# Two-by-two block products of seven instead of eight for 52 blocks of weight columns, and the query decays on VectorE

**Profile.** How to read it: one execution, slowest core, us unless ns; L and a number is a source line. 1 busy time by engine, 2 the same in 40 slices (tenths; PEclk the granted TensorE clock), 3 DMA queues, 4 the chain that set the end, 5 groups by cost and what they waited for, 6 DMA issues and landing times.

```text
span 3370.6 us, 43537 instructions
## 1 busy us (share of the span) xinstructions
PE 3316.9 (98%) x15738; PEld 2733.5 (81%) x15738; DVE 1938.0 (57%) x2454; ACT 1399.8 (42%) x2422; POOL 1471.0 (44%) x996
## 2 busy tenths in 40 slices
PE   8999999999999999999999999999999999999999
PEld 7778888888888887777888888887888888778887
DVE  6666762854444587784375444457745546535455
ACT  6446660544444436764144445545423324112011
POOL 1121114467777730024346777773534435223340
PEclk9999999999999999999999999999999999999999
DMA  5010012322333331111232233332111111111241
GB/s 217 20 44 17 18 41 100 137 100 100 106 107 119 113 141 41 47 47 70 75 137 99 102 125 113 111 115 108 51 50 62 37 62 50 57 44 62 100 149 63
DMA packets 70968, 283.18 MB, mean 84 GB/s; under 512 B 8048, under 2 KB 12656, under 8 KB 61328
## 3 DMA queue, kind: packets, MB, share of 16 engines
q1 hardware_dynamic: 60176, 236.35, 19.9%
q10 hardware_dynamic: 10624, 44.63, 3.6%
HBM read 249.23 MB, written 30.41 MB: 83 GB/s over the span
## 4 chain that ended last, share of the span: by engine, by line
PE 84%; DVE 6%; issue 3%; ACT 3%; POOL 2%; DMA 0%; ACTq 0%; DVEq 0%; SPq 0%; POOLq 0%
PE G L1062 37%; PE AUX L1469 13%; PE G L1532 10%; PE G L1556 4%; PE G L1805 3%; PE G L1301 2%; PE AUX L1684 2%; PE AUX L1582 2%; PE AUX L1363 2%; POOL slot_lo L890 1%; PE AUX L1430 1%; PE AUX L1353 1%; PE G L1184 1%; PE AUX L1343 1%; PE G L1124 1%
## 5 line engine op out<-in xcount | busy, mean ns | idle before, releaser
L1062 PE MATMUL G<-Hhi,whi 128*128 128x512 f32 x1552 | 631.6, 407 | 7.4 <-DVE Hlo L3062 2.8
L841 POOL CAST whi<-wraw 128x1024 fp32r<-128x1024 f32 (+1 forms) x123 | 135.8, 1104 | 1104.1 <-PE G L1062 593.9
L1062 PE MATMUL G<-Hlo,whi 128*128 128x512 f32 x1552 | 605.6, 390 | 0.0
L1062 PE MATMUL G<-Hhi,wlo 128*128 128x512 f32 x1552 | 605.6, 390 | 0.0
L1062 PEld LDWEIGHTS G<-Hhi,whi 128*128 128x128 f32 x1552 | 292.1, 188 | 74.5 <-issue 7.1
L1062 PEld LDWEIGHTS G<-Hlo,whi 128*128 128x128 f32 x1552 | 292.3, 188 | 62.7 <-issue 5.7
L1062 PEld LDWEIGHTS G<-Hhi,wlo 128*128 128x128 f32 x1552 | 291.8, 188 | 61.9
L843 POOL TENSOR_TENSOR wlo<-wraw,whi 128x1024 fp32r<-128x1024 f32 (+1 forms) x123 | 307.0, 2496 | 9.9
L890 POOL TENSOR_TENSOR slot_lo<-raw_even,slot_hi 128x512 fp32r<-128x512 f32 x156 | 207.9, 1333 | 120.1 <-ACT slot_hi L2189 118.5
L890 POOL TENSOR_TENSOR slot_lo<-raw_odd,slot_hi 128x512 fp32r<-128x512 f32 x156 | 204.6, 1315 | 102.8 <-ACT slot_hi L2189 102.8
L3286 DVE TENSOR_TENSOR X<-G,X 128x1024 f32<-128x1024 f32 x120 | 146.7, 1223 | 142.5 <-PE G L1532 142.5
(11 more groups left out here) (547 smaller groups left out, 8083.5 us busy)
## 6 DMA issues: line engine op xcount, KB each, us to landing
wraw<-wjobs SPq DMA_DIRECT2D x148, 512.0 KB, 3.2
b_hi<-operand_tiles SPq DMA_DIRECT2D x60, 512.0 KB, 6.4
b_lo<-operand_tiles SPq DMA_DIRECT2D x60, 512.0 KB, 7.1
raw_even<-up_units SPq DMA_DIRECT2D x14, 1024.0 KB, 4.8
raw_odd<-up_units SPq DMA_DIRECT2D x14, 1024.0 KB, 4.8
raw_even<-down_units SPq DMA_DIRECT2D x12, 1024.0 KB, 4.7
raw_odd<-down_units SPq DMA_DIRECT2D x12, 1024.0 KB, 4.7
mw_raw<-wjobs SPq DMA_DIRECT2D x16, 512.0 KB, 5.0
```

The source lines that it names most:

```text
L841: pool.tensor_copy(whi[:, par, 0:kt], wraw[:, par, 0:kt]).then_inc(w_hi, 1)
L1062: mm = pe.matmul(G[:, par if psum is None else psum, cols], w[:, par, k, :], x[:, k, cols], start=(i == 0 and j == 0), stop=(i == kt - 1 a ...
```

**Old kernel.**

- median of 3 runs: 3370.66 us (3370.11 to 3372.89)
- the profiled execution, its span: 3370.6 us
- PE busy: 3316.9 us (98%)
- DVE, ACT, POOL busy: 1938.0, 1399.8, 1471.0 us (57%, 42%, 44%)
- chain that ended last: PE 84%, DVE 6%, issue 3%, ACT 3%, POOL 2%
- granted TensorE clock, mean: 0.997 of full speed

**Reference program.**

```python
h = x @ w_in                       # x is rms-normed; 1024 x (512+512+1024+1024+16+1024+1024+2048)
q, k, v, gate_a, alpha_low, pool_in, gate_b, merge_logits = split(h)
log_alpha = log_sigmoid(alpha_low @ w_alpha_up + b_alpha) / 16
# per head (4 of 128 keys, 256 values), per chunk of 64 tokens, G = cumsum(log_alpha):
scores[t, s] = sum_d q[t, d] * k[s, d] * exp(-|G[t, d] - G[s, d]|)
o = scores @ v + (q * exp(G)) @ state
state = exp(G_last) * state + (k * exp(G_last - G)).T @ v
y_a = rmsnorm(o) * gla_norm_g * silu(gate_a)
y_b = (trailing_means(pool_in) - pool_in) @ w_pool_grp * pool_scale * silu(gate_b)
g_a, g_b = split(sigmoid(merge_logits + b_merge))
y = (g_a * (y_a @ w_proj_a) + g_b * (y_b @ w_proj_b)) @ w_out
out = layernorm(2 ** 0.25 * x + y)
```

**Change tried.** The 52 jobs become 26 units of two jobs. A unit multiplies a 2x2 of weight blocks (128 outputs by 512 features) with a 2x2 of activation blocks (512 features by 512 tokens) by seven products of sums of blocks (84 matmuls of 128x512) instead of eight (96). The seven activation operands (blocks and sums of blocks) are made once, at the start of the layer; five stay on the chip, and the place of the sixth is refilled from memory during each unit with one of two, for the unit's last product and the next unit's. For each unit GpSimd adds and subtracts weight blocks (four sums of 128x512) and makes the low parts, ScalarE makes the high parts and copies intermediate sums out of PSUM (three or four of 128x512), and VectorE adds and subtracts the products (pair_exit). VectorE also takes over dq. The loop over heads is unrolled, the parts between the steps are set anew (PART_ENDS), and the high and low parts of y_a, for the first projection, are made in the last unit from a copy that went through memory. The core of the diff:

```diff
+UNITS = 5 * KV - 1 + 3 + KV
+GATE_UNIT = UNITS - KV
...
+UNIT_ORDER = (UP_ORDER[1], UP_ORDER[0])
...
+def unit_banks(i):
+
+    return ((0, 2, 1), (3, 2, 1), (0, 2, 3), (1, 2, 3))[i % 4]
...
+PART_ENDS = ((14, 23, 33, 43, 53, 63, 73, 84),) + ((10, 21, 31, 42, 52, 63, 73, 84),) * (KV - 1)
+SPAN_PARTS = (2, 2, 2, 1, 2, 2, 2, 1)
...
+        def pair_operand(name, part, k):
+
+            H = (Hhi, Hlo)[part]
+            if name in ("t1", "t2"):
+                return TX[:, k + (4 if name == "t2" else 0), slice(HALF, S) if (name == "t1") == (part == 0) else slice(0, HALF)]
+            low = name in ("b11", "t3")
+            return H[:, k + (0 if low else 4), slice(0, HALF) if name in ("b11", "b21", "t4") else slice(HALF, S)]
+
+        def streamed_tiles(part):
+
+            return (Hhi, Hlo)[part][:, 4:8, 0:HALF]
...
+            def load_streamed(i):
+
+                sp.wait_ge(m_used, USED + 7 * i + 2)
+                for half in range(2):
+                    ks = slice(2 * half, 2 * half + 2)
+                    for part in range(2):
+                        sp.dma_start(streamed_tiles(part)[:, ks, :].bitcast(F32), operand_tiles[i % 2, part][:, ks, :])\
+                          .then_inc(up_in[half], 16)
...
-            splits(START["gla"] + 2, START["gla"] + 6)
-            with pool.Fori(0, KV) as h:
-                def decayed(step):
-
-                    pool.wait_ge(g_exp, h * (STEPS + 1) + step)
-                    pool.wait_ge(g_w, h * STEPS + min(step, STEPS))
-                    pool.tensor_tensor(dq[:], gq[:], decs[step % 2][:], ALU.mult).then_inc(g_dq, 1)
-
-                def split_ahead(j):
-
-                    split(h * HEAD_JOBS + (START["gla"] + j), h * (HEAD_JOBS // 2) + (START["gla"] + j) // 2, j % 2, True)
-
-                decayed(1)
-                decayed(2)
...
+            total(x11, x11, x12, ALU.subtract)
+            total(x12, x22_, x12, ALU.subtract)
+            split(START["gla"] + 2, START["gla"] // 2 + 1, 0, True)
+            pool.wait_ge(m_sum, T_SUMS + 2)
+            total(x22_, x22_, x11, ALU.add)
+            pool.wait_ge(m_sum, T_SUMS + 3)
+            total(x21, x21, x22_, ALU.subtract)
+            split(START["gla"] + 3, START["gla"] // 2 + 1, 1, True)
...
+            def pair_low(n):
+
+                i, j = n // 7, n % 7
+                name = order_of(i)[j]
+                a11, a12, a21, a22 = (pair_block(i, x) for x in ("a11", "a12", "s3", "a22"))
+                if j == 0:
+                    pool.wait_ge(down_in[i % 2], (PAIRS + i // 2 + 1) * 16)
+                    pool.wait_ge(m_lo, USED + n)
+                    pool.tensor_tensor(pair_s1[:], a21, a22, ALU.add).then_inc(m_sum, 1)
+                    pool.tensor_tensor(a21, a11, a21, ALU.subtract).then_inc(m_sum, 1)
+                pool.wait_ge(m_hi, USED + n + 1)
+                pool.tensor_tensor(cell_lo[n % 3][:], pair_block(i, FACTORS[name][0]), cell_hi[n % 3][:], ALU.subtract)\
+                    .then_inc(m_lo, 1)
+                if name == "p1":
+                    pool.wait_ge(m_lo, USED + n + 1)
+                    pool.wait_ge(m_sum, SUMMED + 4 * i + 2)
+                    pool.tensor_tensor(a11, pair_s1[:], a11, ALU.subtract).then_inc(m_sum, 1)
+                elif name == "p6":
+                    pool.wait_ge(m_lo, USED + n + 1)
+                    pool.tensor_tensor(a11, a11, a12, ALU.subtract).then_inc(m_sum, 1)
...
+                pool.tensor_copy(whi[:, par], wraw[:, par]).then_inc(w_hi, 1)
+                pool.wait_ge(w_hi, n + 1)
+                pool.wait_ge(m_used, USED + 7 * UNITS - 1 - par)
+                pool.tensor_tensor(wlo[:, par], wraw[:, par], whi[:, par], ALU.subtract).then_inc(w_split, 1)
...
-                        for q in range(first, last_part):
-                            if not (last and q >= 128):
-                                next_part(q % 16, h * HEAD_JOBS + (START["gla"] + 4 + q // 16), q // 16 % 2, shift, eng="dve")
-
+                        for q in range(140 * h + first, min(140 * h + last_part, 28 * (GATE_UNIT - 3))):
+                            pair_part(q)
+
+                    ends = PART_ENDS[h]
                     weights(0)
                     turn_values(h, 0)
-                    parts(0, 8)
+                    parts(0, 7)
                     turn_values(h, 1)
-                    parts(8, 12)
+                    parts(7, ends[0])
                     for step in range(1, LEVELS + 1):
                         weights(step)
-                        parts(12 * step, 12 * (step + 1))
+                        parts(ends[step - 1], ends[step])
...
+            def pair_part(q):
+
+                i, j, k = q // 28, q % 28 // 4, q % 4
+                n, first = 7 * i + j, i % 2 == 0
+                name = order_of(i)[j]
+                weight, x = FACTORS[name]
+                a, d, e = unit_banks(i)
+                bank = {"p1": a, "p6": a, "p7": a, "p5": d, "p3": d, "p2": e, "p4": a if first else e}[name]
+                start = name in ("p1", "p5", "p2") or (name == "p4" and not first)
+                copied, left = copies_before(i), copies_before(i - 1)
+                if k == 0:
+                    if name == "p1":
+                        if i < 2:
+                            pe.wait_ge(evac["dve"], BASE["gla"]["dve"] + 5 + i)
+                        elif first:
+                            pe.wait_ge(c_row[1], i - 1)
+                        else:
+                            pe.wait_ge(m_exit, READ + left)
+                    elif j == 1:
+                        if i:
+                            pe.wait_ge(m_exit, READ + left + (2 if first else 1))
+                    elif name == "p6":
+                        pe.wait_ge(m_x, COPIED + copied + 1)
+                    elif name == "p5":
+                        if i:
+                            pe.wait_ge(m_exit, READ + left + 3)
+                        else:
+                            pe.wait_ge(evac["dve"], BASE["gla"]["dve"] + 6)
+                    elif name == "p7":
+                        pe.wait_ge(m_x, COPIED + copied + (2 if first else 3))
+                    elif name == "p3":
+                        pe.wait_ge(m_x, COPIED + copied + (3 if first else 4))
+                    elif name == "p4":
+                        pe.wait_ge(m_exit, READ + copied + 2)
+                    pe.wait_ge(m_lo, USED + n + 1)
+                    if i == 0 and name == "p6":
+                        pe.wait_ge(early_lo, T_LOW + 3)
+                if i == 0 and name == "p5":
+                    pe.wait_ge(m_ul, LOWS + 4 + k + 1)
+                elif i == 0 and name == "p7":
+                    pe.wait_ge(m_ul, LOWS + 4)
+                if j == 6 and k % 2 == 0:
+                    pe.wait_ge(up_in[k // 2], (RAWS[k // 2] + 2 * (i + 1)) * 16)
+                w = slice(k * P, (k + 1) * P)
+                for at, (y, part) in enumerate(((cell_hi, 0), (cell_hi, 1), (cell_lo, 0))):
+                    mm = pe.matmul(bank_of(bank), y[n % 3][:, w], pair_operand(x, part, k), start=(start and k == 0 and at == 0),
+                                   stop=(k == 3 and at == 2), skip_group_check=not start)
+                if k == 3:
+                    mm.then_inc(m_used, 1)
...
+            def pair_high(n):
+
+                i, j = n // 7, n % 7
+                weight = FACTORS[order_of(i)[j]][0]
+                if n >= 3:
+                    act.wait_ge(m_used, USED + n - 2)
+                act.wait_ge(down_in[i % 2], (PAIRS + i // 2 + 1) * 16)
+                if weight in SUM_AT:
+                    act.wait_ge(m_sum, SUMMED + 4 * i + SUM_AT[weight])
+                act.copy(cell_hi[n % 3][:], pair_block(i, weight)).then_inc(m_hi, 1)
+
+            def pair_step(n):
+
+                i, j = n // 7, n % 7
+                name = order_of(i)[j]
+                a, d, e = unit_banks(i)
+                copies = {"p1": (0, 0, a), "p6": (0, 1, a), "p5": (1, 1, d)}
+                if i % 2:
+                    copies["p4"] = (1, 0, e)
+                if name in copies:
+                    row, col, bank = copies[name]
+                    act.wait_ge(m_used, USED + n + 1)
+                    if name == "p1":
+                        pair_free(i)
+                    act.copy(staging(i)[:, row, col * HALF:(col + 1) * HALF], bank_of(bank)).then_inc(m_x, 1)
+                if n + 3 < 7 * UNITS:
+                    pair_high(n + 3)
...
+                    def decayed(step):
+
+                        dve.wait_ge(g_exp, h * (STEPS + 1) + step)
+                        dve.wait_ge(g_w, h * STEPS + min(step, STEPS))
+                        dve.tensor_tensor(dq[:], gq[:], decs[step % 2][:], ALU.mult).then_inc(g_dq, 1)
+
                     difference(1)
+                    if h == 0:
+                        project(START["gla"] + 3, 1, T[:, 1, :])
+                        for k in range(4):
```

(102 more changed lines are left out.)

437 lines of the change are left out of this document (299 added, 138 removed).

**Forecast.** TensorE was taken to bound the kernel where the change acts: 3370.7 us less 70.8 us of saved matmuls plus 23 us of waits gives 3323 us; predicted 3322 us, 8 times in 10 between 3302 and 3350.

**Outcome.** The kernel needs nearly the same time, 0.24% more.

The changed kernel took 3380.66 us (median) against 3371.04 us before in the same sessions: a ratio of 1.0024, 95% interval 1.0015 to 1.0034. It is slower by a quarter of a per cent. The profiled execution has a span of 3380.7 us. Two single executions far above all others, one of each kernel (7734 and 16161 us), are left out of the ratio.

The account below looks back on a forecast made before the run.

Parts of the forecast that it names:

- TensorE bounds the kernel, and 312 matmuls at 0.227 us are 70.8 us: GLA layer: 26 x 12 = 312 matmuls go, all on the path that sets the end, saving 70.8 us.
- The MLP shows that such units need not starve TensorE: MLP: 441 matmuls start in 100 us, the full rate, with VectorE 42% and GpSimd 73% busy.
- VectorE has about 8 us of work a step, roughly balanced with TensorE, so 0.4 us of wait a step, 13 us: Heads: VectorE's 8 us a step roughly balances TensorE; waits of 0.4 us on each of 32 steps, 13 us.
- 7 us of waiting at the start: Before the first unit: some 40 us of GpSimd work on activation sums, behind 43 us of jobs, costs 7 us.
- Nothing for the pooling: Pooling: the prediction gave back no waits there.
- 3 us for the hand-over to the first projection: Hand-over from the last unit to the first projection: 3 us of waiting.
- The way to slower: Heads: in-order VectorE and ScalarE delay PSUM copies, 2.5 us or more a step, 80 us, about 3390 us; slower given 0.07.

**Why the prediction was wrong.**

The prediction took 70.8 us of saved matmuls, gave back 23 us of waits (13 in the heads, 7 at the start, 3 at the first projection, none in the pooling), and came to 3322 us. The kernel took 3380.7 us. The saving was right. The waits were the step that failed: 80.8 us came back instead of 23, between the first scores of the layer and the start of the second projection, some 58 of them as longer waits of TensorE (62.4 us of waits, 4.0 before) and the rest as slower matmuls around them.

**The main cause.** GpSimd and VectorE lengthen each other's passes over SBUF, and the new units put more of them on both. A unit gives GpSimd eleven passes of 128x512 (seven low parts and four sums); VectorE gets the sums of products and dq. With GpSimd's passes in the units taken away, but for a column of each low part, and all of VectorE's work kept, the kernel took 3331.1 us instead of 3380.7, 50 us less, and VectorE's three passes of a step, 1.65 to 1.82 us in the mean, took 1.22 us each. Not all of the 50 us is shown to be this: with GpSimd's four sums of weights alone left out the kernel took 3353.8 us, 26.9 us less; there TensorE's waits for low parts fell too, by 8.7 us, and no run tells the two effects apart. In the other 22.6 us, from there to 3331.1, TensorE's waits for GpSimd's low parts stayed as they were (11.0 and 10.5 us), ScalarE's passes kept their lengths, and VectorE's three fell from between 1.43 and 1.63 us to 1.22 us. The Trainium skill, "SBUF — State Buffer", section "Who interferes with whom", states the rule: a VectorE instruction with two inputs in SBUF contends with a GpSimd instruction that reads SBUF, and the lock on what they share is exclusive. The traces agree: the passes of VectorE with two SBUF operands are the ones that got long, those with an operand in PSUM took 0.68 us for 128x512 beside GpSimd's passes and 0.69 us without them.

**TensorE bounds the kernel, and 312 matmuls at 0.227 us are 70.8 us.** Right: TensorE's count fell by 312. The price shows in the stage of the pooling and gate_b, which has 84 fewer. With GpSimd's passes taken away TensorE waits for nothing there and it took 161.2 us; before it took 182.7 us with 1.9 us of waits, so the 84 are worth 19.6 us, where the price says 19.1.

**The MLP shows that such units need not starve TensorE.** This is where the failed step began. The MLP runs them at the full rate with GpSimd 73% busy, but with VectorE 42% busy; in the heads VectorE was already 52% busy, and with the units' sums and dq it is 72% busy (83.30 us of 115) beside a GpSimd at 66% (75.87 us). The prediction knew that VectorE's product of keys and decays, dk, took 2.19 us beside GpSimd's dq, and put it at 1.2 to 2.2 us once dq had left GpSimd; it did not set the units' eleven passes against VectorE. A busy share contains the time spent waiting for the other engine. Their sum is no measure either: from 2520 to 2870 us both engines together were busy 360 us in the kernel before, where TensorE never stood idle, and 361 us with the sums of weights and dq both left out, where it stood idle for 9 us.

**VectorE has about 8 us of work a step, roughly balanced with TensorE, so 0.4 us of wait a step, 13 us.** The sign was right, the size was not. The three heads after the first alone gave back 34.4 us, where 24 steps of 0.4 us would be 9.6, and 26 us of the 34.4 went with GpSimd's passes (409.7 to 383.4 us). The prediction took dq and dk at 1.2 to 2.2 us, which they kept (1.65 and 1.74 us), but no wait of TensorE for GpSimd, and none for VectorE's later sums: the sum of squares of each head waited 1.1 us (4.5 in all), because that addition took 2.20 us; with GpSimd's passes taken away it took 1.22 us, and one wait of 0.7 us was left.

**7 us of waiting at the start.** 22.0 us came back in the start and the first head, 13.2 of them also with GpSimd's passes in the units taken away. GpSimd's sums of activations and first weights run beside VectorE's four running sums of the decays: the second of these took 6.58 us, a free one 2.29. ScalarE stands behind them in order (19 us in one wait), and with it the second and third weights. Making the weights first, on both engines, brought only 1.4 us there: ScalarE's copy of the values then stood behind the first decay, and TensorE waited 8.6 us for it. The first scores with decays started at 2407.4 us in the changed kernel, 17.6 us later than before.

**Nothing for the pooling.** 12.0 us came back. They too are of the two engines: with GpSimd's passes taken away the stage took 161.2 us instead of 175.6, less than the 163.6 us that the saved work leaves of the stage before, whose waits went too. The largest single wait was 6.6 us for a sum of block products that stood behind two of VectorE's running sums of the pooling and the passes behind them. These took 17.2 us (2950.05 to 2967.27 us), and 10.5 us with GpSimd's passes taken away (2906.45 to 2916.95 us).

**3 us for the hand-over to the first projection.** It cost 10.1 us, and 2.3 us more in the projection. This is of order: with GpSimd's passes taken away the hand-over took the same 10.9 us. VectorE's last two sums of the last unit stand behind two low parts of y_a each, which took 2.2 us apiece the first time and 1.2 us the second, and TensorE waited 9.9 us for the last sum. From 3090 to 3110 us, in and behind that wait, the granted clock was 0.74 in the mean, a part of it at 1.2 GHz, and the 384 matmuls of the projection took 89.4 us instead of 87.1. Moving the low parts behind the sums brought 4.3 us and left a wait of 5.5 us for the low parts.

**The way to slower.** It was seen as ScalarE's and VectorE's order costing 2.5 us a step, about 3390 us, and given 0.07. The order of the queues at both ends is worth 6 us (3374.3 us with another order there); that of the steps was not varied. The outcome lies near that figure in part for its reason, since TensorE did wait for sums by VectorE and copies by ScalarE. What that reason lacks is GpSimd's passes, which made VectorE's longer.

**dq on VectorE.** This half of the change is a gain: with dq back on GpSimd, ahead of the low parts of each step, and the units kept, the kernel took 3401.7 us. It was no free move either: with dq left out the kernel took 3360.7 us. Without GpSimd's weight sums, though, dq costs nothing that can be told (3353.8 us with it, 3352.4 without).

What stays open: how the 26.9 us of the weight sums divide between earlier low parts and shorter passes of VectorE; how much of the start could be had by moving GpSimd's sums of activations away from VectorE's running sums; and what another engine for the weight sums would bring.

**What to carry to other kernels.**

Before a unit that runs well in one stage is carried to another, list what VectorE does there in passes with two operands in SBUF and what GpSimd does beside them, and count with passes of both that wait for each other. Their busy shares in a profile hide it, since a pass that waits for the other engine counts as busy. A row whose mean lies well above its shortest, or a pass of a few columns that takes a microsecond, is the sign; here the rows before had it, with 2.19 us for dk, which took 1.22 us with GpSimd's passes taken away. How much of it reaches TensorE depends on what hangs on the late passes. A product of these units waits for copies and sums of the same unit and the one before, and the waits listed are for these; that this makes the units more sensitive than the single jobs is argued, and no run shows it by itself. Work saved on TensorE by more sums of operands pays only where those sums find room on that pair.

**What the runs showed of the hardware.**

A VectorE pass of 128x1 float32 with both operands in SBUF took 0.74 us in the mean beside GpSimd's low parts and sums and 0.48 us beside the low parts alone, and one of 128x16 took 0.18 us or 1.15 us in the same stretch. A running sum of 128x1024 with both inputs in SBUF took from 2.29 to 6.58 us; the masked copy of 128x1024 out of PSUM (wts) stayed at 1.32 to 1.38 us. GpSimd's product of 128x1024 took 2.52 us in the kernel before and 3.04 us where it ran beside the units of seven products. In and behind waits of TensorE of 5 to 10 us the granted clock fell to its lower level, 1.2 GHz, for some microseconds (0.66 in the mean from 2380 to 2400 us, 0.74 from 3090 to 3110 us), which put 2.3 us on the first projection. It fell behind shorter waits too: 0.83 in the mean from 2720 to 2730 us, after a wait of 1.9 us.
